# Prompt attention with the query tiles of a pair of heads in the order 0, 7, 1, 6, 2, 5, 3, 4

**Profile.** One profiled execution on the slowest core, in us unless ns is written; L12 is line 12 of the kernel. 1 busy time (PEld: TensorE's weight loads), 2 busy tenths in 40 slices (PEclk: granted clock), 3 DMA queues, 4 the chain that ended last, 5 costly groups with the idle time before them and its releaser, 6 DMA issues.

```text
span 1792.5 us, 22782 instructions
## 1 busy us (share of the span) xinstructions
PE 1531.9 (85%) x8460; PEld 1210.9 (68%) x8460; DVE 801.2 (45%) x1446; ACT 401.0 (22%) x637; POOL 510.5 (28%) x373
## 2 busy tenths in 40 slices
PE   2699999967777564576799999999999999999994
PEld 0577777745555453355587788888888888888883
DVE  5810111006666664322237455544444444555557
ACT  1211011015565120222213311111111111111121
POOL 0200000001000720000035055554444445555537
PEclk8799999987888675798899999999999999999997
DMA  7743443222110707799710211011101111111012
GB/s 303 274 156 141 165 165 131 91 87 83 59 59 0 216 2 213 231 256 251 269 59 24 94 48 47 26 44 47 47 28 42 47 47 47 47 47 47 3 69 88
DMA packets 106764, 183.70 MB, mean 102 GB/s; under 512 B 7209, under 2 KB 57001, under 8 KB 102482
## 3 DMA queue, kind: packets, MB, share of 16 engines
q1 hardware_dynamic: 92642, 159.58, 27.6%
q10 hardware_dynamic: 14064, 23.34, 4.0%
HBM read 159.13 MB, written 23.76 MB: 102 GB/s over the span
## 4 chain that ended last, share of the span: by engine, by line
PE 43%; issue 4%; POOL 3%; DVE 1%; ACT 0%; POOLq 0%; DVEq 0%
PE ps L2270 20%; PE ps L2313 19%; PE ps L2278 2%; PE ps L2244 1%; PE ps L2353 1%; POOL res L1848 1%; POOL back_zrow L1852 1%; DVE res L2195 0%; PE ps L2293 0%; POOL res L1892 0%; POOL back_w_lo L1876 0%; PE ps L2256 0%; DVE back_row_f L2177 0%; POOL res_s L1902 0%; DVE res_s L2195 0%
## 5 line engine op out<-in xcount | busy, mean ns | idle before, releaser
L1858 POOL TENSOR_TENSOR res<-res,back_row_f 128x512 f32<-128x512 f32 x224 | 309.1, 1418 | 366.6 <-DVE back_row_f L2105 365.8
L2270 PE MATMUL ps<-mix_hi,back_w_hi 128*128 128x512 f32 x512 | 201.8, 394 | 0.6
L2105 DVE TENSOR_TENSOR back_row_f<-ps,back_gate_f 128x512 f32<-128x512 f32 x224 | 153.3, 689 | 104.7 <-PE ps L2313 101.9
L2270 PE MATMUL ps<-mix_lo,back_w_hi 128*128 128x512 f32 x512 | 200.0, 391 | 0.0
L2270 PE MATMUL ps<-mix_hi,back_w_lo 128*128 128x512 f32 x512 | 199.8, 390 | 0.0
L2313 PE MATMUL ps<-back_w_hi,back_h_hi 128*128 128x512 f32 x448 | 175.8, 392 | 5.5 <-PE ps L2278 5.5
L2313 PE MATMUL ps<-back_w_hi,back_h_lo 128*128 128x512 f32 x448 | 174.5, 389 | 0.0
L2313 PE MATMUL ps<-back_w_lo,back_h_hi 128*128 128x512 f32 x448 | 174.3, 389 | 0.0
L588 PE MATMUL ps<-inp_whi,z_hi 128*128 128x512 f32 x384 | 153.0, 398 | 10.8 <-DVE inp_wlo L542 9.3
L588 PE MATMUL ps<-inp_whi,z_lo 128*128 128x512 f32 x384 | 150.3, 391 | 0.0
L588 PE MATMUL ps<-inp_wlo,z_hi 128*128 128x512 f32 x384 | 150.2, 391 | 0.0
(11 more groups left out here) (335 smaller groups left out, 2641.2 us busy)
## 6 DMA issues: line engine op xcount, KB each, us to landing
back_w_raw<-in_w_ff SPq DMA_DIRECT2D x32, 1024.0 KB, 5.2
inp_room<-in_w_ada SPq DMA_DIRECT2D x16, 1024.0 KB, 5.5
proj<-inp_row ACTq DMA_DIRECT2D x48, 256.0 KB, 2.2
room_K<-in_cache_k SPq DMA_DIRECT2D x48, 256.0 KB, 8.8
room_V<-in_cache_v SPq DMA_DIRECT2D x48, 256.0 KB
mod_w<-in_w_ada SPq DMA_DIRECT2D x8, 1024.0 KB, 12.1
x<-in_w_in ACTq DMA_DIRECT2D x16, 512.0 KB, 5.7
inp_room<-in_w_ada_f SPq DMA_DIRECT2D x8, 1024.0 KB, 4.9
```

The costliest lines, as they stand in the source:

```text
L1858: pool.tensor_tensor(dst, dst, row_f[o % 3][:], ALU.add).then_inc(y_added, 1)
L2105: dve_.tensor_tensor(row_f[o % 3][:], ps[:, 5 + o % 3, :], gate_of(t, c), ALU.mult).then_inc(gated2, 1)
L2270: mm = pe.matmul(ps[:, u, :], w[:, k, j * P:(j + 1) * P], z[:, k, rows], start=(k == 0 and a == 0), stop=(k == KT - 1 and a == 2))
```

**Starting point.**

| what | value |
|---|---|
| time before, median of 3 runs | 1794.03 us (1788.54 to 1796.59) |
| profiled execution: its own time, its span | 1794.24 us, 1792.5 us |
| TensorE matmul busy | 1531.9 us (85% of the span) |
| VectorE busy | 801.2 us (45%) |
| ScalarE busy | 401.0 us (22%) |
| GpSimd busy | 510.5 us (28%) |
| 412 to 577 us, which holds the four passes: TensorE, VectorE, ScalarE busy | 132.81, 109.61, 101.41 us |

**Task.**

```python
ATT_BRANCHES = ((128, 1), (512, 4), (2048, 16))
    ...
    for window, dil in ATT_BRANCHES:
        o, lse = _dilated_branch_prompt(qa, ka, va, window, dil)
        outs.append(o)
        lses.append(lse)
    att = _combine(outs, lses).reshape(B, S, ATT_WIDTH)
```

**Patch.** The eight query tiles of a pass are taken in the order 0, 7, 1, 6, 2, 5, 3, 4. A step m of a pass now works on tile ORDER[m]; units, semaphores and buffers count steps, and columns of queries, results and key blocks follow the tile.

```diff
+    ORDER = (0, 7, 1, 6, 2, 5, 3, 4)
...
-        width = lambda u: (u // 2 + 1) * P
+        width = lambda u: (ORDER[u // 2] + 1) * P
...
-                    def scores(q):
-
-                        if q:
-                            pe.wait_ge(scored, base + 2 * q)
+                    def scores(m):
+
+                        q = ORDER[m]
+                        if m:
+                            pe.wait_ge(scored, base + 2 * m)
                         w = (q + 1) * P
...
-                        for k in range(u // 2 + 1):
+                        for k in range(width(u) // P):
                             mm = pe.transpose(banks(ps, 4, 2)[:, k * P:(k + 1) * P], prob[u % 4][:, k * P:(k + 1) * P], ident[:])
...
-                    def values(q):
-
-                        pe.wait_ge(probT_done, base + 2 * q + 2)
+                    def values(m):
+
+                        q = ORDER[m]
+                        pe.wait_ge(probT_done, base + 2 * m + 2)
                         for k in range(q + 1):
                             for h in range(2):
                                 mm = pe.matmul(banks(ps, 6, 2)[head(h), q * P:(q + 1) * P], v[s][:, k, head(h)],
-                                               probT[(2 * q + h) % 4][:, k * P:(k + 1) * P], start=(k == 0), stop=(k == q))
+                                               probT[(2 * m + h) % 4][:, k * P:(k + 1) * P], start=(k == 0), stop=(k == q))
```

**After the run.** The edit cost 0.7% of the run time.

| what | before | after |
|---|---|---|
| time, median of 20 runs | 1793.32 us (1784.72 to 1806.04) | 1807.59 us (1793.63 to 1816.5) |
| profiled execution: time, span | 1794.24 us, 1792.5 us | 1815.6 us, 1813.8 us |
| attention stage: from the first copy of turned queries to the last copy of results | 170.9 us | 181.7 us |
| low clock (0.50) inside the four passes, from windows of 0.1 us | 13.7 + 10.2 + 13.7 + 10.2 = 47.8 us | 17.1 + 17.1 + 17.1 + 17.1 = 68.3 us (17.07 to 17.10 each) |

The ratio is 1.007, 95% interval 1.0044 to 1.0096, which is 8 to 17 us.

A forecast was written before the change was run, and what follows sets the result against it. No engine is full inside a pass; a loop of hand-offs between engines sets the pace. Held-up scores 8, low clock 4, shorter ends -10 sum to +2 us: 1796 us, between 1783 and 1810.

The forecast's parts named there:

- The likeliest outcome: Whole kernel: time within half a per cent of before, chance 0.54, against 0.2 faster and 0.26 slower.
- the next scores held up behind a long row: Middle of a pass: scores wait for turn, copy, turn where a short row follows; 2.0 us a pass, 8 us in all.
- long turns at the low clock: First long row of a pass, at clock 0.50: turns take twice as long; about 1 us a pass remains, 4 us.
- a shorter end of each pass: Drain of the last tile, five blocks: fewer turns, value products and normalising; about 2.5 us off a pass, 10 in all.
- The way named for the other side: Start of last three passes: early tile 7 keeps the clock up, about 4 us each, near 1784 us; faster: chance 0.2.

**Why the prediction was right, and where its sum was wrong.**

The forecast was 2 us more, 1796 us; measured were 14 us more, 1807.59 against 1793.32 (ratio 1.007, 1.0044 to 1.0096). The direction and the range of 1783 to 1810 held. The likeliest outcome, no change within half a per cent, did not come: the forecast time is a ratio of about 1.001, below the measured interval. The forecast added three terms over the four passes, each of which handles one pair of heads: 8 us for the next scores held up behind a long row, 4 us for long turns at the low clock, less 10 us for a shorter end of each pass. Each of the three was too small, and they did not cancel. That the sum came out just above zero was in part luck: the stall and the shorter end together stood at -0.5 us a pass and measured +0.5 in the second one.

The main cause of the slowdown: the long row in second place stands where TensorE is granted only half its clock (0.50, the 1.2 GHz level), and the clock stays there for longer. Low clock inside the four passes went from 47.8 to 68.3 us, and the attention stage from 170.9 to 181.7 us. When transposes whose result nobody uses filled TensorE's idle time in both orders, the clock stood at 1.00 (2.4 GHz) through the last three passes, and of the 8.4 us that these passes lost to the new order, 1.4 were left. With the same kind of alternation behind three light tiles (0, 1, 2, 7, 3, 6, 4, 5) and nothing filled, the stage took 171.2 us. With the long row early and nothing else alternating (0, 7, 1, 2, 3, 4, 5, 6) it took 183.5 us.

The Trainium skill says, in "TensorE: Matmul & The Clock Gate", Part 1, that the throttled state is the default and that activity releases it. This case's trace agrees: in the second pass the clock came back after 10.2 us of a stretch in which TensorE was busy for 86% of the time, and in the new order after 17.1 us of one in which it was busy for 67%.

The second pass can be taken apart by the starts of its first and its last scores; the step of a tile is the time from its scores to those of the next tile. Unfilled, before:

```profile
453.56 0.33 PE L762 MATMUL ps<-att_khi,att_qhi 64*128 64x128 f32 x2 [0.29 <-PE ps L779]
...
480.06 0.50 PE L762 MATMUL ps<-att_khi,att_qhi 64*128 64x512 f32 x2
```

Unfilled, the changed order, with the scores of tiles 7 and 1 between:

```profile
457.38 0.33 PE L764 MATMUL ps<-att_khi,att_qhi 64*128 64x128 f32 x2 [0.29 <-PE ps L782]
460.38 0.79 PE L764 MATMUL ps<-att_khi,att_qhi 64*128 64x512 f32 x2 [2.46 <-DVE att_top L866]
...
467.09 0.58 PE L764 MATMUL ps<-att_khi,att_qhi 64*128 64x256 f32 x2 [0.68 <-DVE att_top L866]
473.62 0.79 PE L764 MATMUL ps<-att_khi,att_qhi 64*128 64x512 f32 x2
...
490.63 0.50 PE L764 MATMUL ps<-att_khi,att_qhi 64*128 64x512 f32 x2
```

The old order with the clock held by the filling:

```profile
462.55 0.33 PE L774 MATMUL ps<-att_khi,att_qhi 64*128 64x128 f32 x2 [0.29 <-PE ps L792]
...
487.34 0.50 PE L774 MATMUL ps<-att_khi,att_qhi 64*128 64x512 f32 x2
```

The changed order with the clock held:

```profile
466.23 0.33 PE L776 MATMUL ps<-att_khi,att_qhi 64*128 64x128 f32 x2 [0.29 <-PE ps L795]
469.24 0.50 PE L776 MATMUL ps<-att_khi,att_qhi 64*128 64x512 f32 x2 [0.34 <-DVE att_top L881]
...
474.42 0.39 PE L776 MATMUL ps<-att_khi,att_qhi 64*128 64x256 f32 x2 [0.47 <-DVE att_top L881]
478.91 0.51 PE L776 MATMUL ps<-att_khi,att_qhi 64*128 64x512 f32 x2
...
495.44 0.50 PE L776 MATMUL ps<-att_khi,att_qhi 64*128 64x512 f32 x2
```

- The shorter end of a pass, whose last row has five blocks instead of eight, put at 2.5 us: right in kind, too small. From the last scores to the closing copy of the second pass it took 13.33 us (493.39 - 480.06) and takes 9.44 (500.07 - 490.63): 3.9 us less. In the first pass it is 3.6 us less. What the exponential and the copy of the last row save stands in that chain too, and the sum left it out.
- The stall of the next scores behind turn, copy and turn of a long row, put at 2.0 us a pass: right in kind, too small. With the clock held, the stretch from first to last scores is 4.4 us longer in the new order (29.21 against 24.79 us). By steps, those of tiles 1, 2 and 3 grew by 1.95, 0.73 and 0.39 us, 3.1 together; the filling stands in TensorE's order too, with 15 more transposes a pass in the new order, so that this is taken as an upper bound.
- A term that was missing: the long row leaves the end of the pass, but its own step, 5.18 us, enters the loop in place of that of tile 4, 3.87: 1.3 us of the gain at the end come back there.
- The clock, put at 1 us a pass: the term that moved the sum most, once loop and end are set against each other. It was priced as if the light tiles behind the long row ran at the full clock, that is, as if the stretch at 0.50 kept its length. That stretch grew by 3.4 to 6.8 us a pass. With the clock held, the last three passes gain 12.16 us in the new order and 5.24 in the old, a difference of 2.3 us a pass. The steps of tiles 7 and 1 show it: 6.71 and 6.53 us unfilled, 5.18 and 4.49 with the clock held. The price does not follow the length of the stretch alone: it grew by 6.8, 3.4 and 6.8 us in the second, third and fourth pass, and the clock's part of the loss was 2.3, 2.4 and 2.2 us. What the long row's own work at half speed costs and what the longer stretch costs was not separated.
- The way named for the other side, that the heavy tile 7 early would keep the clock from falling: the opposite came. The clock stood at 0.50 near the start of every pass, and came back later. TensorE was idle for a third of that stretch in the second pass, where it had been idle for a seventh; that the idle time is what kept the clock low is borne out by the filled runs, in which it stayed at 1.00.

Together, for the second pass: 4.4 (loop) - 3.9 (end) + 2.3 (clock) = 2.8 us, of 2.86 measured; the forecast had 2.0 - 2.5 + 1.0 = 0.5. Of the 2.3 us between them, 1.3 are the clock's and 1.0 the hand-offs', as the loop was 2.4 worse and the end 1.4 better than forecast.

What stays open: the stage accounts for 10.8 us, in one execution of each kernel, of a median difference of 14.3, whose interval reaches from 8 to 17 us. No run showed that the change touches anything outside the stage: the stretch behind it, up to the first turn of the cached keys, was 5.8 us longer with the change, but 9.7 longer in the old order with TensorE's idle time filled.

**What to carry to other kernels.**

In a loop that engines pass to each other, a new order of long and short work is priced at the clock of the place where each piece lands, and then once more for whether the new waits keep TensorE at the low level for longer. Put light pieces where TensorE is slow anyway, and look at how long the stretches at 0.50 become. When a long piece is taken out of the end, count the step that it adds to the middle.

**What had not been expected of the hardware.**

The stretch at the low clock has no fixed length. With the same instructions in another order it went from 10.2 and 13.7 us a pass to 17.1 us, and the order with one early long row gave 13.7 and 17.1. Extra transposes on TensorE, which compute nothing that is used, shortened the last three passes of the unchanged order from 125.81 to 120.57 us, since they held the clock at 1.00. Transposes of the identity alone also raised it: ahead of the loop, TensorE ran nothing else from 392.55 to 408.42 us, and the granted clock went from 0.50 to 1.00 at 397.8.
